# Gate products of a recurrent branch as two row tiles of 64 rows, with VectorE and ScalarE reordered and y stored in long runs

### Which function is being tuned?

```python
xb = xf.reshape(B, T, RG_BLOCKS, RG_BW)                    # RG_BLOCKS 16, RG_BW 64
r = jax.nn.sigmoid(jnp.einsum('btnc,ncd->btnd', xb, wa).reshape(B, T, D_RNN) + ba)
i = jax.nn.sigmoid(jnp.einsum('btnc,ncd->btnd', xb, wx).reshape(B, T, D_RNN) + bx)
log_a = -RG_C * r * jax.nn.softplus(-lam)
a = jnp.exp(log_a)
b = jnp.sqrt(-jnp.expm1(2.0 * log_a)) * (i * xf)
_, h = lax.associative_scan(_lin_comb, (a, b), axis=1)
...
y = _rmsnorm(x, final_norm_g)
```

### What does the change do?

- The gate weights of a block become one 128 x 128 tile: rows 0 to 63 hold the 64x64 block of wa and then that of wx for the first 64 channels; rows 64 to 127 hold those of wx and then wa for the other 64. Each product has 64 rows of the array and 128 output partitions. The first half gives r in partitions 0 to 63 and i in 64 to 127, the second half the reverse.
- For blocks 0 to 5 all eighteen products stand together in the middle of the keys, alternating between the halves of rows; half 0 goes to bA, half 1 to bB. Blocks 6 and 7 use bB alone, one half after the other.
- ScalarE makes four Tanh of 64 partitions in place of two of 128 (for i it reads the other half of the partitions), and conv_start, rg_hi, the log gates and the decay change places.
- VectorE: the taps of block j before `evaluate` (the multiplication of the multiplier and the resets), the log gates of the next token tile before the evacuation of the next block, the sums of the log gates and rg_lo at the end. The columns of block 6 are split by GpSimd and not by VectorE.
- y is stored as (128, 8 x 129), so that a store of half of it takes 2064 bytes from each partition; the second store is issued by ScalarE's queue.

```diff
+        def y_store(queue, i):
+            n = KB // 2 * ON
+            queue.wait_ge(y_done, i + 1)
+            queue.dma_start(O["y"][:, n * i:n * (i + 1)], YG[:, n * i:n * (i + 1)]).then_inc(y_stored, 16)
...
+            def row_tile(out, h, n, p):
+                r, c = slice(h * P // 2, (h + 1) * P // 2), slice(n * NW, (n + 1) * NW)
+                w, x = ((gwh, xch), (gwh, xcl), (gwl, xch))[p]
+                return mm(out[:, n], w[r], x[r, c], start=p == 0, stop=p == 2, tile_position=(h * P // 2, 0))
+            def gates(m):
+                pe.wait_ge(xcs_done, 2 * (m + 1))
+                pe.wait_ge(gws_done, 2 * (m + 1))
+                pe.wait_ge(ext_done, 2 * m + 6)
+                pe.wait_ge(tr_done, 2 * m)
+                pe.wait_ge(ti_done, 2 * m)
+                for n in range(3):
+                    for p in range(3):
+                        for h, out in enumerate((bA, bB)):
+                            ins = row_tile(out, h, n, p)
+                            if n == 2 and p == 2:
+                                ins.then_inc(gate_mm, 1)
+            def half_gate(m, h):
+                if h == 0:
                     pe.wait_ge(xcs_done, 2 * (m + 1))
                     pe.wait_ge(gws_done, 2 * (m + 1))
...
+                pe.wait_ge(tr_done, 2 * m + h)
+                pe.wait_ge(ti_done, 2 * m + h)
                 for n in range(3):
-                    c = slice(n * NW, (n + 1) * NW)
-                    ins = split_mm(bB[:, n], blk(gwh, half, P), blk(gwl, half, P), xch[:, c], xcl[:, c], True, True)
+                    for p in range(3):
+                        ins = row_tile(bB, h, n, p)
                 ins.then_inc(gate_mm, 1)
...
-                    pe.wait_ge(ext_done, 2 * j - 1)
+                    pe.wait_ge(tr_done, 2 * j - 5)
+                    pe.wait_ge(ti_done, 2 * j - 5)
...
-                gate(j - 2, 0)
                 suffix(j - 2)
-                keys(j - 2)
-                gate(j - 2, 1)
+                keys(j - 2, range(KB // 2))
+                gates(j - 2)
+                keys(j - 2, range(KB // 2, KB))
...
             keys(NPT - 1)
+            q(1)
+            q(2)
             suffix(NPT - 1)
             pe.wait_ge(g_done, NPT)
-            gate(KB - 2, 0)
-            q(1)
-            q(2)
-            gate(KB - 2, 1)
+            half_gate(KB - 2, 0)
             q(3)
+            half_gate(KB - 2, 1)
             key(0)
             key(1)
-            gate(KB - 1, 0)
+            half_gate(KB - 1, 0)
             key(2)
             zown()
-            gate(KB - 1, 1)
+            half_gate(KB - 1, 1)
             key(3)
...
+            def tr_half(m, h):
+                act.wait_ge(gate_mm, 2 * m + 1 + h)
                 act.wait_ge(w_done, m)
+                b, r = (bA if m < KB - 2 and h == 0 else bB), row_half(h)
+                a(view3(rt[r]), b[r], ACT.Tanh, scale=0.5, bias=d(0, m)[r]).then_inc(tr_done, 1)
```

More of the change, by code:

```diff
@@ L67 @@
 _at = 0
-for _n, _w in [(x, KB) for x in ("g1", "w0", "w1", "w2", "w3", "b", "ba", "bx", "lam", "gn", "g2", "gf")] + [
+for _n, _w in [(x, KB) for x in ("g1", "w0", "w1", "w2", "w3", "b", "ba", "bx", "lam", "gn", "g2", "gf", "bx0", "bx1")] + [
         ("reset", 8), ("h0", KB), ("rgst", 3 * KB), ("fst", 2 * UB), ("f0", UB), ("f1", UB), ("f2", UB), ("fb", UB),
@@ L195, in build @@
         assert 2 * KB * OWN <= 5 * QK
[L197 to L200, removed]
+        gw = new("rg_gate_weights", P)
+        gwl, gwh = new("rg_gate_weights_lo", P, F32R), new("rg_gate_weights_hi", P, F32R)
+        mask = at("causal_mask", top[0] - 4 * 3 * P, P, I32)
         xch, xcl = (at(f"rg_xc_{n}", W0 + RING_RG * 4096 + TB * i, T, F32R) for i, n in enumerate(("hi", "lo")))
@@ L207, in build @@
         cst = new("consts", 2)
-        der = new("rg_derived", 5 * KB)
+        der = new("rg_derived", 6 * KB)
         rtok = new("rms_by_token", 2 * NPT)
@@ L396, in _ @@
                 unit(u)
[L397 to L400, removed]
+            y_store(sp, 0)
             sp.wait_ge(y_stored, 16 * 2)
@@ L472, in step @@
                     pool.wait_ge(der_done, n[0])
-                dd = [der[:, i * KB:(i + 1) * KB] for i in range(5)]
+                dd = [der[:, i * KB:(i + 1) * KB] for i in range(6)]
                 step(g.tensor_scalar(dd[1], allpar("lam"), -1.0, 0.0, ALU.mult, ALU.max))
@@ L479, in derived @@
                 step(g.tensor_scalar(dd[0], allpar("ba"), 0.5, None, ALU.mult))
-                step(g.tensor_scalar(dd[1], allpar("bx"), 0.5, None, ALU.mult))
+                step(g.tensor_scalar(dd[1], allpar("bx0"), 0.5, None, ALU.mult))
+                step(g.tensor_scalar(dd[5], allpar("bx1"), 0.5, None, ALU.mult))
                 step(g.tensor_copy(later_r, later))
@@ L493, in _ @@
                         tokens_load(t)
-                if m < KB - 2:
+                if m < KB - 1:
                     columns_split(m)
@@ L575, in zg, with keys @@
                 else:
-                    pe.wait_ge(ti_done, KB - 2)
+                    pe.wait_ge(tr_done, 2 * (KB - 2))
+                    pe.wait_ge(ti_done, 2 * (KB - 2))
                 mm(z_bank(i), glr[:, tokens(i)], wgs, start=True, stop=True).then_inc(zg_mm, 1)
-            def keys(i):
+            def keys(i, blocks=range(KB)):
                 if i == 0:
@@ L586, in keys @@
                 pe.wait_ge(kd_done, i)
-                for k in range(KB):
+                for k in blocks:
                     t = slice(k * T + tokens(i).start, k * T + tokens(i).stop)
                     ins = split_mm(b7, XH[:, t], XL[:, t], blk(WKH, k, QK), blk(WKL, k, QK), k == 0, k == KB - 1)
-                ins.then_inc(k_mm, 1)
+                if k == KB - 1:
+                    ins.then_inc(k_mm, 1)
             def suffix(i):
                 if i == 0:
-                    pe.wait_ge(der_done, 8)
+                    pe.wait_ge(der_done, 9)
                 pe.wait_ge(gl_done, i + 1)
@@ L719, in _ @@
             pe.wait_ge(xn_done, 4)
-            pe.wait_ge(ext_done, 2 * KB - 1)
+            pe.wait_ge(tr_done, 2 * KB - 5)
+            pe.wait_ge(ti_done, 2 * KB - 5)
             q(0)
@@ L748, in kx_first @@
             def kx_first():
-                pe.wait_ge(ti_done, KB)
+                pe.wait_ge(ti_done, 2 * KB)
+                pe.wait_ge(tr_done, 2 * KB)
                 n = 0
@@ L1060, in tokens_hi, with row_half, ti_half @@
                 a(XTH[t], blk(XT, t, D), ACT.Copy).then_inc(xth_done, 1)
-            def tr(m):
-                act.wait_ge(gate_mm, 2 * m + 1)
+            def row_half(h):
+                return slice(h * P // 2, (h + 1) * P // 2)
+            def tr_half(m, h):
+                act.wait_ge(gate_mm, 2 * m + 1 + h)
                 act.wait_ge(w_done, m)
-                a(view3(rt), bB, ACT.Tanh, scale=0.5, bias=d(0, m)).then_inc(tr_done, 1)
+                b, r = (bA if m < KB - 2 and h == 0 else bB), row_half(h)
+                a(view3(rt[r]), b[r], ACT.Tanh, scale=0.5, bias=d(0, m)[r]).then_inc(tr_done, 1)
+            def ti_half(m, h):
+                act.wait_ge(gate_mm, 2 * m + 1 + h)
+                if m == KB - 1:
+                    act.wait_ge(rgo_done, KB)
+                else:
+                    act.wait_ge(scan_done, m)
+                b, r, other = (bA if m < KB - 2 and h == 0 else bB), row_half(h), row_half(1 - h)
+                i = it7 if m == KB - 1 else it
+                a(view3(i[r]), b[other], ACT.Tanh, scale=0.5, bias=d((1, 5)[h], m)[other]).then_inc(ti_done, 1)
             def kx_copy(c):
@@ L1069, in kx_copy, with decay @@
                 a(KX[c], banks[:, 3 + c % 3], ACT.Identity, scale=par("g1", c)).then_inc(kx_done, 1)
-            act.wait_ge(der_done, 8)
+            def decay(i):
+                act.wait_ge(R_mm, i + 1)
+                act.wait_ge(kd_done, i)
+                a(er, b6, ACT.Exp, scale=1.0 / 16).then_inc(er_done, 1)
+            act.wait_ge(der_done, 9)
+            rg_hi(4)
+            decay(0)
             for j in range(2, KB + 2):
                 m, i = j - 2, j - 2
-                if j + 2 < KB:
-                    rg_hi(j + 2)
                 act.preload_act_table_set(TANH_EXP)
@@ L1079, in _ @@
                     q_copy(0)
[L1080 to L1086, removed]
-                    q_copy(1)
-                act.wait_ge(tr_done, m + 1)
+                    q_copy(1)
+                if m < KB - 2:
+                    tr_half(m, 0)
+                    ti_half(m, 0)
+                    ti_half(m, 1)
+                    tr_half(m, 1)
+                if m == KB - 2:
+                    tr_half(m, 0)
+                    ti_half(m, 0)
+                    q_copy(2)
+                    ti_half(m, 1)
+                    tr_half(m, 1)
+                if j == KB - 2:
+                    act.wait_ge(rg_mm, KB - 1)
+                    act.dma_start(XN, I["x_own"]).then_inc(xn_loaded, 16)
+                act.wait_ge(tr_done, 2 * m + 2)
```

(62 more changed lines are left out.)

14 lines of the change are left out of this document (2 added, 12 removed).

### What did one profiled run look like?

One profiled execution on the slowest core, in us unless ns is written; L12 is line 12 of the kernel. 1 busy time (PEld: TensorE's weight loads), 2 busy tenths in 40 slices (PEclk: granted clock), 3 DMA queues, 4 the chain that ended last, 5 costly groups with the idle time before them and its releaser, 6 DMA issues.

```text
span 543.0 us, 10694 instructions; the slowest of 8 cores (537.0 to 543.0 us)
## 1 busy us (share of the span) xinstructions
PE 520.7 (96%) x3689; PEld 485.6 (89%) x3689; DVE 303.2 (56%) x558; ACT 249.5 (46%) x420; POOL 73.9 (14%) x75
## 2 busy tenths in 40 slices
PE   7999999999999879999999999999999999999992
PEld 6978898998999779888777999999999999999992
DVE  4879979999979978583324423011235555551111
ACT  5865658667676757642124213000245555552000
POOL 0285243251350241000000000000000000000000
PEclk9999999999999999999999999999999999999997
DMA  7913311011010489424244449999988999999873
GB/s 205 319 44 117 126 42 49 1 49 50 1 54 1 127 260 325 158 79 78 77 156 143 164 142 263 295 304 282 303 255 296 284 294 301 287 279 308 275 234 39
DMA packets 28132, 95.90 MB, mean 177 GB/s; under 512 B 3352, under 2 KB 5208, under 8 KB 28080
## 3 DMA queue, kind: packets, MB, share of 16 engines
q1 hardware_dynamic: 25392, 86.67, 51.7%
q0 software_dynamic: 2400, 7.94, 4.9%
q10 hardware_dynamic: 288, 0.61, 0.3%
HBM read 93.54 MB, written 1.71 MB: 175 GB/s over the span
## 4 chain that ended last, share of the span: by engine, by line
PE 71%; DVE 14%; issue 6%; DMA 4%; ACT 3%; DVEq 1%; SPq 0%; ACTq 0%
PE banks L703 42%; PE banks L527 7%; PE banks L529 7%; PE banks L528 7%; DMA w_raw<-in_w 3%; PE banks L826 3%; DVE rg_xc L1332 2%; DVE rg_mult L1496 2%; DVE rg_i_b L1489 1%; DVE rg_ext L1323 1%; DVE rg_i_b L1426 1%; PE banks L849 1%; DVE x_tokens_lo L1430 1%; PE banks L823 1%; DMA x_raw<-in_x 1%
## 5 line engine op out<-in xcount | busy, mean ns | idle before, releaser
L703 PE MATMUL banks<-xn,w_raw 128*128 128x131 f32 x768 | 87.1, 275 | 0.2 <-issue 0.2
L703 PEld LDWEIGHTS banks<-xn,w_raw 128*128 128x128 f32 x768 | 86.7, 189 | 0.3 <-issue 0.3
L703 PE MATMUL banks<-xn_own,w_raw 128*128 128x131 f32 (+1 forms) x640 | 81.8, 278 | 2.3 <-DMA w_raw<-in_w 2.3
L703 PEld LDWEIGHTS banks<-xn_own,w_raw 128*128 128x128 f32 x640 | 77.9, 190 | 4.6 <-issue 3.3
L527 PE MATMUL banks<-x_hi,w_hi 128*128 128x348 f32 x192 | 63.4, 330 | 1.8 <-DVE x_lo L1281 1.5
L528 PE MATMUL banks<-x_lo,w_hi 128*128 128x348 f32 x192 | 62.8, 327 | 0.0
L529 PE MATMUL banks<-x_hi,w_lo 128*128 128x348 f32 x192 | 62.5, 326 | 0.0
L703 PE MATMUL banks<-ffn_act,w_raw 128*128 128x129 f32 x384 | 44.0, 274 | 0.0
L703 PEld LDWEIGHTS banks<-ffn_act,w_raw 128*128 128x128 f32 x384 | 43.5, 191 | 0.0
L527 PEld LDWEIGHTS banks<-x_hi,w_hi 128*128 128x128 f32 x192 | 36.9, 192 | 3.2 <-issue 3.2
L528 PEld LDWEIGHTS banks<-x_lo,w_hi 128*128 128x128 f32 x192 | 37.1, 193 | 0.3
(11 more groups left out here) (293 smaller groups left out, 1034.9 us busy)
## 6 DMA issues: line engine op xcount, KB each, us to landing
w_raw<-in_w SPq DMA_DIRECT2D x154, 512.0 KB, 5.4
x_raw<-in_x SPq DMA_DIRECT2D x7, 522.0 KB, 11.2
x_tokens<-in_x_tokens POOLq DMA_DIRECT2D x7, 512.0 KB, 8.4
rg_gate_weights<-in_rg_gates POOLq DMA_DIRECT2D x8, 128.0 KB, 2.4
w_raw<-in_w SPq DMA_DIRECT2D x2, 384.0 KB, 8.5
xn_own<-in_x_own ACTq DMA_DIRECT2D x1, 592.0 KB, 4.5
x_own<-in_x_own POOLq DMA_DIRECT2D x1, 592.0 KB, 7.2
x_raw<-in_x SPq DMA_DIRECT2D x3, 174.0 KB, 4.5
```

The source lines that it names most:

```text
L703: ins = mm(out, blk(raw[s], k, P), rhs(k), start=first and k == 0, stop=last and k == KB - 1)
```

### How fast was the old version?

| | |
|---|---|
| median of 3 runs | 546.66 us (545.59 to 547.4) |
| the profiled execution | 544.56 us, its span 543.0 us |
| TensorE busy | 520.7 us (96%), clock granted 0.994 |
| VectorE busy | 303.2 us (56%) |
| ScalarE busy | 249.5 us (46%) |
| GpSimd busy | 73.9 us (14%) |
| DMA | 95.90 MB, mean 177 GB/s |

### What was predicted before the run?

The prediction took the column-block loop to be bound by TensorE, with VectorE level with it. It summed 546.7 - 8.5 (row tiles) + 2.4 (four rounds) + 1 (last blocks) - 3 (store) = 538.6 us, range 533 to 545 us.

### What happened to the run time?

New time over old: 1.026, so slower.

The kernel became slower: 562.01 us against 546.0 us, a ratio of 1.026 (95% interval 1.023 to 1.029), some 14 us. (The ratios in this document leave out executions in which the cores of one half of the chip showed a lower granted clock and took longer, as in two of the five of the kernel after, at 582.64 and 609.78 us.) The profiled execution has a span of 559.6 us on its slowest core, core 7, as the one before had it on core 7 with 543.0 us.

The account below looks back on a forecast made before the run.

Parts of the forecast that it names:

- That the row tiles overlap: Gate products of blocks 0 to 5: pairs of 64-row products in different array halves overlap, nine steps of 0.158 us.
- That this shortens a round by 1.4 us, 8.5 us in all: Column-block loop of the recurrent branch: overlapping gate products save 1.4 us per round, 8.5 us in six rounds.
- The chain "of about 20 us": In a loop round: gates, four Tanh, conv_start, taps, log gate and suffix back to the gates, added up to about 20 us.
- the 0.6 us taken back in each of four rounds: Four full loop rounds: longer ScalarE work and VectorE's losses beside GpSimd cost 0.6 us each, 2.4 us in all.
- The half Tanhs: ScalarE in each loop round: each Tanh as two halves of 64 rows at 1.14 us each, 2.3 us more per round.
- 1 us for the last blocks: Last two blocks, 6 and 7: TensorE now waits for half Tanhs, 1 us more.
- The store, 3 us: End of the kernel: y stores in pieces of 2064 bytes, not 516, on two queues take 3 us less.
- The other side, 551.7 us: Whole kernel: row tiles save nothing, ScalarE's chain and half Tanhs cost TensorE time, store saves 3 us; slower, chance 0.08.

### Why was the prediction wrong?

The prediction was 538.6 us, by 8.5 us less for the row tiles, 2.4 us back in four rounds of the loop for ScalarE's longer work and VectorE's losses, 1 us back in the last blocks, and 3 us less for the store of y. In place of 6 us less, the loop up to the sixth suffix sum took 7 us more; in place of 1 us more, the last blocks took 9 us more; the store alone came nearly as forecast. Point by point:

- **That the row tiles overlap: right.** Pairs of 64-row products start 0.16 us apart, where single products of 128 rows did before, and the eighteen start within 1.4 us where they took 2.85. The Trainium skill, TensorEngine Tiling (Array Packing), Gotcha 1: PSUM Pressure, says that different row tiles write to different banks and cannot access the same one at a time; the kernel writes its two halves to different banks, and they overlap in the trace. No run here has both in one bank. TensorE's own gain was 1.1 us in a round and not 1.4, since the steps into the row tiles, between the first two pairs and back out took 0.32, 0.27 and 0.24 us, where the forecast took 0.158 us for every step.
- **That this shortens a round by 1.4 us, 8.5 us in all: wrong, and this step failed.** The prediction called the loop bound by TensorE "with VectorE level with it", and then counted only TensorE's side. VectorE was busy for 20.2 us of a round of 21.4 us and waited for no other engine in it (the rest is short gaps), so it could give nothing. With nearly all products of one row tile placed ahead of the other's, which costs TensorE 0.9 us more for a block, a middle round took 22.55 us and not more than 23.33 us. The main cause of the slowdown in the loop is VectorE's sequence: in the kernel after TensorE's two waits in a round, 2.9 us, are both for VectorE. It had 17.95 us of own work in a round, short gaps included, in both kernels and lost 3.3 and 3.5 us in operations that ran beside GpSimd's; what came new is a wait of 1.54 us for ScalarE's start of the taps (waits of 1.88 us in all for 0.17). That makes 23.33 us for 21.40 us. With the three operations of the sum of the log gates moved into that wait, and nothing else changed, a round took 21.14 us and the kernel 1.009 times the time before, not 1.026.
- **The chain "of about 20 us" and the 0.6 us taken back in each of four rounds: missed.** The round took 23.33 us, 1.9 us more than before. The chain left out that VectorE's sum of the log gates and split of the weights now stand ahead of the decayed keys and the input gate, just where GpSimd's split runs, and that ScalarE's start of the taps must wait until the input gate has read the same buffer. Two operations of 0.43 and 0.69 us took 1.67 and 2.76 us there. With that split cut to 8 of 1044 columns, a round took 20.98 us and VectorE was busy 17.27 us for 20.52. The Trainium skill, SBUF — State Buffer, section SBUF: two separate sides, has VectorE and GpSimd share one pair of ports under an exclusive lock, for an instruction of VectorE with two inputs in SBUF beside one of GpSimd that reads SBUF among others; the one that starts first has the ports for its whole length. The trace agrees for the longer loss: VectorE's subtraction of 2.76 us starts 0.24 us after GpSimd's and ends 0.6 us after it, which is about what the operation takes by itself. For the other it does not show that order: by its record VectorE's operation of 1.67 us starts 0.31 us ahead of GpSimd's and still ends 0.30 us behind it.
- **The half Tanhs, 2.3 us more on ScalarE: right in size (17.57 us busy for 14.97), and not what set the round.** With GpSimd's split cut, VectorE waits 2.40 us for the step behind them and a round takes 20.98 us. By that trace they would have kept most of the gain even without the rest; no run tested it.
- **1 us for the last blocks: 8.8 us measured, the larger miss.** The multiplication of the own tokens was placed behind a sum that GpSimd's split of block 6, new there, stretched by 3.3 us. TensorE waited 4.8 us, and its next 16 records took 3.57 us for 1.95 at a granted clock of 0.52. With that split back on VectorE, the own tokens ahead of the sum, and the sum of the other rounds in the wait, the kernel took 546.37 us, a ratio of 1.0004 to before. These three changes of order take back what was lost and no more. That kernel has the new store of y, and the kernel before with this store alone took 543.76 us; the row tiles have gained nothing in it.
- **The store, 3 us: right in mechanism, 2.3 us measured** with the store changed alone in the kernel before (543.76 us for 546.08).
- **The other side, 551.7 us, was named for the wrong reason**: row tiles one after the other. They overlapped.

What stays open: the last 1.9 us between the loop and the state products of the kernel with the three orders changed; whether the kernel before would have gained from less work on TensorE at an unchanged order, since leaving out half of its gate products also changed what ran beside GpSimd and the clock; and what the row tiles would give beside a VectorE with room. With the sum moved VectorE waits 1.91 us in a round for products that stand behind the gates, so the overlap may count there.

### What carries over to other kernels?

Where two engines are both full, as here with 21.2 and 20.2 us busy in 21.4 us, work taken from one of them gave nothing, since the other had no room: add up the other engine's round, own work, stretched operations and waits, before the saving is counted. An operation that takes longer in one place than in another may be a wait in disguise; look for what ran beside it on the engine that shares its ports, and do not place the operations that a third engine waits for next to it. When an order is changed, look for the buffer that two iterations share: a step put right behind its last reader waits for the whole chain of that reader.

### What did the runs show of the hardware?

- With 1.4 us less of TensorE's work in each round, the kernel before became slower, by 0.9%. A shorter stage of one engine moved GpSimd's start, and so which of VectorE's operations it met: one on 8 columns took 2.37 us, for 1.49 us in the kernel before and 0.17 us with nothing beside it.
- In that kernel the granted clock on core 2 was 0.81 through a whole round in which TensorE never waited, and the round took 22.07 us; in the rounds of the other kernels shown here it was 1.00.
- Eighteen products of 64 rows, alternating between the two halves of the array, cost TensorE 1.7 us where eighteen of 128 rows cost 2.9 us; the steps into and out of them took 0.32 and 0.24 us, and those between pairs 0.16 us.
- Behind a wait of 4.8 us the granted clock was 0.52 for 3.3 us, and behind one of 3.57 us in another kernel 0.50 for 3.8 us.
- The two stores of y in pieces of 516 bytes took 6.6 us to land on core 7 before, those in pieces of 2064 bytes on two queues 2.2 us after.
